# Layer 1's modulation products move out of layer 0's attention: eight into layer 0's routing, sixteen into layer 1's attention

## What was changed

Layer 1's 24 products leave layer 0's attention. Those of the first third (eight) are done in layer 0's routing, in the places of throw-away products; six throw-away products stay behind them, in another bank. Their pieces are loaded into ring slots ahead of the expert pieces that took these slots before, and the third is turned in layer 0's expert 1. The other sixteen are done in layer 1's attention, one every two steps, and the rows made from them are stored by GpSimd in layer 1.

```diff
-        ADA_LATER = [(0, 1), (0, 2), (1, 0), (1, 1), (1, 2)]
-        for n in range(8 * len(ADA_LATER)):
-            at = n if n < QKV_TURNS else QKV_TURNS + (n - QKV_TURNS) * 9 // 4
+        ada_due = [{}, {}]
+        for n in range(16):
+            for l, at in ((0, n), (1, 2 * n)):
+                third = 1 + n // 8
+                ada_due[l].setdefault(at, {})["products"] = (l, third, n % 8)
...
+            def ada_piece(l, third, k):
+                return load(w_ada[l, k * P:(k + 1) * P, third * 2048:(third + 1) * 2048], 2048)
...
 def attention(l, s, step):
-                    if l == 0:
-                        ada_hook(step)
+                    ada_hook(l, step)
...
 def project_and_route(l):
                 load_at_once(l)
+                ada = [ada_piece(1, 0, k) for k in range(KT)] if l == 0 else []
...
                 def turn_tokens(i):
-                    if i == last or l:
+                    if l:
                         throw_away(WARM_TURN)
+                    elif i == last:
+                        for k in (0, 1, 2):
+                            ada_products(1, 0, k, ada[k])
...
                 def score(i):
-                    if i == last or l:
+                    if l:
                         throw_away(WARM_SCORE)
+                    elif i == last:
+                        ada_products(1, 0, 3, ada[3])
...
-            def choose(l):
+            def choose(l, ada):
-                throw_away(WARM_CHOICE)
+                if l:
+                    throw_away(WARM_CHOICE)
+                else:
+                    ada_products(1, 0, 4, ada[4])
                 pe.wait_ge(aff_ready, l + 1)
...
-                throw_away(WARM_RANKS)
+                if l:
+                    throw_away(WARM_RANKS)
+                else:
+                    for k in (5, 6, 7):
+                        ada_products(1, 0, k, ada[k])
+                    throw_away(WARM_REST, TURN_BANK)
...
 def experts(l):
+                    if l == 0 and e == 1:
+                        ada_turn(1, 0)
```

More of the change, by code:

```diff
@@ L31 @@
 ADA_BANK, TURN_BANK = 7, 6
-WARM_TURN, WARM_SCORE, WARM_CHOICE, WARM_RANKS, WARM_ROWS, WARM_TOKENS = 7, 3, 6, 20, 4, 20
+WARM_TURN, WARM_SCORE, WARM_CHOICE, WARM_RANKS, WARM_ROWS, WARM_TOKENS, WARM_REST = 7, 3, 6, 20, 4, 20, 6
 GATE_COL = 1696
@@ L373, in unit_base @@
             return 32 * (2 * l + s) if l == 0 else 64
-        ADA_LATER = [(0, 1), (0, 2), (1, 0), (1, 1), (1, 2)]
         QKV_TURNS = 16
-        ada_due = {}
-        for n in range(8 * len(ADA_LATER)):
-            at = n if n < QKV_TURNS else QKV_TURNS + (n - QKV_TURNS) * 9 // 4
[L383 to L389, removed]
+        ada_due = [{}, {}]
[3 more added lines that the diff above has]
+                ada_due[l].setdefault(at, {})["products"] = (l, third, n % 8)
+                if n % 8 == 7:
+                    ada_due[l][at]["move"] = (l, third)
+                    ada_due[l].setdefault(at + 2, {})["turn"] = (l, third)
+                    if third == 2:
+                        ada_due[l].setdefault(at + 4, {})["rows"] = l
         def row_tiles(l):
@@ L533, in mm, with throw_away, ada_products @@
                 return nc.tensor.matmul(o, a, b, start=start, stop=stop, skip_group_check=True)
-            def throw_away(n):
+            def throw_away(n, bank=ADA_BANK):
                 for _ in range(n):
-                    mm(psum[:, ADA_BANK, 0:P], ident, ident)
-            def ada_products(l, third, k):
+                    mm(psum[:, bank, 0:P], ident, ident)
+            def ada_piece(l, third, k):
+                return load(w_ada[l, k * P:(k + 1) * P, third * 2048:(third + 1) * 2048], 2048)
+            def ada_products(l, third, k, n=None):
                 if k == 0:
                     begin(("ada", l, third), bank=ADA_BANK)
-                n, w = piece(w_ada[l, k * P:(k + 1) * P, third * 2048:(third + 1) * 2048], 2048)
+                if n is None:
+                    n = ada_piece(l, third, k)
+                pe.wait_ge(slot_filled[slot_of[n]], counts[n])
+                w = pieces[n]
                 for g in range(4):
@@ L603, in ada_rows, with ada_hook @@
                 end(nc.tensor.transpose(psum[0:96, b, 0:P], modcol[:, l, :, :].rearrange("p s c -> p (s c)"), ident), b)
-            def ada_hook(step):
-                due = ada_due.get(step, {})
+            def ada_hook(l, step):
+                due = ada_due[l].get(step, {})
                 if "turn" in due:
@@ L670, in qkv @@
                         if l == 0 and turns[0] < QKV_TURNS:
-                            ada_hook(turns[0])
+                            ada_hook(0, turns[0])
                             turns[0] += 1
@@ L906, in project_and_route @@
                 end(score(last), scores)
+                return ada
             def gather_rows(l, part, k0):
@@ L937, in choose @@
                 end(ins, b)
-                throw_away(WARM_ROWS)
+                throw_away(WARM_ROWS, ADA_BANK if l else TURN_BANK)
                 pe.wait_ge(onehot_ready, 2 * first_tile(l) + len(tiles(l)))
@@ L1095, in _ @@
                 x_transposes("hT", 0, t, (1, ), bank=FIRST_BANKS[t - 2])
-            step = QKV_TURNS
             for l in range(DEPTH):
@@ L1099, in _ @@
                 while l == 0 and turns[0] < QKV_TURNS:
-                    ada_hook(turns[0])
+                    ada_hook(0, turns[0])
                     turns[0] += 1
+                step = QKV_TURNS if l == 0 else 0
                 for s in streams(l):
@@ L1104, in _ @@
                 gates(l)
-                project_and_route(l)
-                choose(l)
+                choose(l, project_and_route(l))
                 experts(l)
@@ L1201, in _ @@
                 pool.dma_start(wr[:, :, :], w_router[l].rearrange("(k p) e -> p k e", p=P)).then_inc(router_in, 16)
-                if l == 0:
-                    store_rows(0)
+                store_rows(l)
                 filled(pool, ("T", l, 1, 31))
@@ L1210, in _ @@
                 norm_par(l, True)
-                if l == 0:
-                    store_rows(1)
         @block.scalar
@@ L1282, in qkv @@
                         if o == 0:
-                            act.wait_ge(mod_cols, 7)
+                            act.wait_ge(mod_cols, 5)
                         modulated("hT", l, t, SC1, SH1, (0, 1) if o < 2 else (0,))
@@ L1287, in qkv @@
                         if l == 0 and turns:
-                            ada_hook(turns - 1)
+                            ada_hook(0, turns - 1)
                         turns += 1
@@ L1432, in _ @@
                     for n in range(QKV_TURNS - 3, QKV_TURNS):
-                        ada_hook(n)
+                        ada_hook(0, n)
+                step = QKV_TURNS if l == 0 else 0
                 for s in streams(l):
@@ L1498, in _ @@
                 gathered(0)
+                if l == 0:
+                    ada_move(1, 0)
                 Wd = D * M // P
@@ L1917, in experts @@
                         mark(bank_drained[b])
+                    if l == 0 and e == 1:
+                        ada_columns(1, 0)
                     if e == RAISE_AT:
```

## The program it belongs to

```python
for l in range(DEPTH):                                   # DEPTH = 2
    last = l == DEPTH - 1
    mod   = silu(c)     @ w_ada[l] + b_ada[l]            # w_ada[l]: 1024 x 6144
    mod_c = silu(c_ctx) @ w_ada[l] + b_ada[l]
    sh1, sc1, g1, sh2, sc2, g2 = split(mod, 6)           # the same for mod_c
    h = x * (1 + sc1) + sh1                              # and the context tokens
    lat = project_heads(h, w_in[l], ...)
    y = mix_latent(lat, cts, ...)                        # attention A, B, C; gates; w_branch; w_out
    x = layer_norm(ALPHA * x + g1 * y, ln1_g[l], ln1_b[l])
    h = x * (1 + sc2) + sh2
    y = expert_choice_ffn(h, w_router[l], w_gate[l], w_up[l], w_down[l])
    x = layer_norm(ALPHA * x + g2 * y, ln2_g[l], ln2_b[l])
    # context tokens take the same steps in layer 0 only (not last)
```

## Where the time went without the edit

| what | value |
|---|---|
| time, median of 3 (lowest to highest) | 1745.07 us (1743.33 to 1748.67) |
| profiled execution: span | 1743.7 us |
| busy TensorE, VectorE, ScalarE | 1512.4, 507.1, 400.2 us |
| DMA | 522.71 MB, mean 300 GB/s |

### Profiler output for the unedited kernel

How to read it: one execution, slowest core, us unless ns; L and a number is a source line. 1 busy time by engine, 2 the same in 40 slices (tenths; PEclk the granted TensorE clock), 3 DMA queues, 4 the chain that set the end, 5 groups by cost and what they waited for, 6 DMA issues and landing times.

```text
span 1743.7 us, 23509 instructions
## 1 busy us (share of the span) xinstructions
PE 1512.4 (87%) x9968; PEld 832.1 (48%) x9968; DVE 507.1 (29%) x1002; ACT 400.2 (23%) x860; POOL 23.2 (1%) x47
## 2 busy tenths in 40 slices
PE   7999998999999998899888899899997667676764
PEld 3544346888885343433222375578863233332322
DVE  0243666434552000011010365765620000000003
ACT  1222676222321010200000142854320001000000
POOL 1000000000000000000000100000000000000000
PEclk9999999999999999999999999999997788877767
DMA  9644932323558999999999931056989999999995
GB/s 367 243 177 198 420 111 64 113 81 112 193 220 310 422 421 421 421 420 421 422 421 421 330 112 49 1 174 194 361 360 420 421 421 421 421 420 421 421 421 223
DMA packets 101510, 522.71 MB, mean 300 GB/s; under 512 B 11024, under 2 KB 13344, under 8 KB 47136
## 3 DMA queue, kind: packets, MB, share of 16 engines
q1 hardware_dynamic: 97712, 509.97, 73.3%
q0 software_dynamic: 3392, 10.85, 1.9%
q10 hardware_dynamic: 304, 0.40, 0.1%
HBM read 520.04 MB, written 1.15 MB: 299 GB/s over the span
## 4 chain that ended last, share of the span: by engine, by line
PE 58%; SPq 21%; DMA 14%; DVE 4%; ACT 1%; issue 1%; DVEq 0%; ACTq 0%
PE psum L533 54%; SPq L1121 21%; DMA ring<-in_w_down 7%; DMA ring<-in_w_up 5%; PE psum L618 4%; DMA A<-in_w_down 2%; DMA ring<-in_w_ada 1%; DVE X L1881 1%; ACT hT L1267 0%; DVE X L1774 0%; DVE X L1775 0%; DVE small L1744 0%; DVE PR L1763 0%; DVE small L1749 0%; DVE stats L1887 0%
## 5 line engine op out<-in xcount | busy, mean ns | idle before, releaser
L533 PE MATMUL psum<-ring,A 128*32 128x256 f32 (+1 forms) x1920 | 278.5, 548 | 76.2 <-DMA ring<-in_w_up 41.5
L533 PE MATMUL psum<-ring_r,h_hi 128*128 128x512 f32 x704 | 219.7, 394 | 6.9 <-DVE h_lo L1781 5.8
L533 PE MATMUL psum<-A 128*32 128x256 f32 (+5 forms) x1152 | 182.8, 534 | 33.9 <-DMA A<-in_w_up 17.8
L533 PEld LDWEIGHTS psum<-ring,A 128*32 128x32 f32 (+1 forms) x1920 | 89.1, 137 | 251.1 <-issue 105.7
L1915 DVE TENSOR_TENSOR W<-W,psum 128x512 f32<-128x512 f32 (+1 forms) x32 | 17.8, 555 | 542.0 <-PE psum L533 542.0
L533 PE MATMUL psum<-ring,PR 128*32 128x256 f32 (+1 forms) x1080 | 142.7, 493 | 36.8 <-DMA ring<-in_w_down 36.7
L533 PE MATMUL psum<-ring,hT 128*128 128x512 f32 (+3 forms) x512 | 162.9, 471 | 3.4 <-issue 1.3
L533 PE MATMUL psum<-ring_r,h_lo 128*128 128x512 f32 x384 | 150.7, 392 | 0.0
L533 PEld LDWEIGHTS psum<-ring_r,h_hi 128*128 128x128 f32 x704 | 133.1, 190 | 35.5 <-issue 6.6
L533 PEld LDWEIGHTS psum<-A 128*32 128x32 f32 (+3 forms) x1152 | 60.6, 143 | 123.8 <-issue 57.8
L533 PEld LDWEIGHTS psum<-ring,hT 128*128 128x128 f32 x512 | 85.1, 192 | 69.2 <-issue 66.9
(11 more groups left out here) (204 smaller groups left out, 1449.1 us busy)
## 6 DMA issues: line engine op xcount, KB each, us to landing
ring<-in_w_down SPq DMA_DIRECT2D x93, 1024.0 KB, 25.6
ring<-in_w_up SPq DMA_DIRECT2D x85, 1024.0 KB, 25.3
ring<-in_w_gate SPq DMA_DIRECT2D x80, 1024.0 KB, 25.3
ring<-in_w_ada SPq DMA_DIRECT2D x40, 1024.0 KB, 14.6
A<-in_w_up SPq DMA_DIRECT2D x40, 1024.0 KB, 26.0
A<-in_w_gate SPq DMA_DIRECT2D x38, 1024.0 KB, 26.3
ring<-in_w_in SPq DMA_DIRECT2D x36, 1024.0 KB, 5.2
A<-in_w_down SPq DMA_DIRECT2D x28, 1024.0 KB, 26.1
```

Of the source, the lines that this page charges most:

```text
L533: return nc.tensor.matmul(o, a, b, start=start, stop=stop, skip_group_check=True)
```

## Timing with the edit

New time over old: 1.0044, so close to no change.

| | before | changed |
|---|---|---|
| time, median | 1744.40 us | 1754.28 us (1750.50 to 1754.66) |
| ratio, with 95% interval | | 1.0044 (1.0029 to 1.0059), about 7.7 us slower (the medians lie 9.9 us apart) |
| span of the profiled execution | 1743.7 us | 1748.3 us |
| its own time | | 1750.5 us |

A forecast was written before the change was run, and what follows sets the result against it. The prediction took TensorE to set the pace in layer 0's attention, with little idle in layer 1's, and DMA to bound layer 0's experts. Its terms, -18 + 13 + 14 = +9 us, were taken as +7: 1752 us, range 1741 to 1762 us.

The forecast's parts named there:

- forecast 18 us: Layer 0's attention: 24 products and three turns leave, about 27 us of TensorE; 18 us gained, as ScalarE and VectorE soon bind.
- last correction: Whole kernel: sum of +9 us lowered to +7 us, as layer 0's gain may be nearer the full 27 us.
- the three forecast terms: Layer 0's attention -18 us, layer 0's experts +13 us, layer 1's attention +14 us.
- forecast 14 us: Layer 1's attention: 16 products, two turns and rows add about 19 us; TensorE is 88% busy, so 14 us lost.
- forecast 13 us: Layer 0's experts, DMA-bound: eight pieces ahead of expert pieces take 20 us, some 7 us hidden, 13 us lost.
- The other side: Layer 0's attention returns nearly 27 us, layer 1's products cost 8, DMA hides 10 of 20: 1736 us; chance of faster 0.13.
- The products in place of the throw-away ones: Layer 0's routing: the moved products replace throw-away work of about the same length.

## Review

### Why the prediction was right, and where its account was not

The prediction said 1752 us, 7 us slower, and 1754.28 us was measured, 7.7 us slower by the ratio 1.0044 (1.0029 to 1.0059). The main cause: layer 0's attention gave back 19.3 us, and 27.8 us were lost in two other places: 12.9 us in layer 0's experts, whose loads came later in a stage that the DMA bounds, and 14.9 us in layer 1's attention, where TensorE had little idle time. Both halves were run by themselves. With only the first third moved the kernel took 1751.95 us (ratio 1.0046), with only the other two thirds moved 1747.32 us (1.0012). The first half is most of the loss; the second is nearly an exchange.

**Layer 0's attention: forecast 18 us, 19.3 measured.** The prediction took 27 us of TensorE work away and held that ScalarE and VectorE would soon bind. For ScalarE that came true. TensorE's waits in this attention, before and then changed (us in total, times, longest), show waits for ScalarE's softmax that double once the products are gone, 0.4 us for VectorE, and none for a load:

```profile
PE psum L618 <- ACT PR L1374: 3.0, 3, 1.4
PE psum L533 <- ACT W L1388: 1.4, 2, 0.9
PE psum L533 <- ACT PR L1374: 1.0, 1, 1.0
```

```profile
PE psum L532 <- ACT PR L1391: 4.7, 10, 1.0
PE psum L623 <- ACT PR L1391: 3.8, 5, 1.4
PE psum L532 <- ACT W L1404: 2.2, 4, 0.9
PE psum L623 <- DVE PR L1780: 0.4, 1, 0.4
```

Over the whole stretch from the table load to layer 0's gates, before and then changed (length, then the busy us of TensorE; its idle time is the difference), TensorE's work fell by 25.4 us and its idle time rose by 6.1 us, which gives the 19.3:

```profile
40.66:279.62 238.96, 229.26 (x1233) 110.13 (x1232) 117.84 (x367) 111.01 (x322) 4.02 (x7) 1.00 0.58 219
```

```profile
37.41:257.07 219.66, 203.91 (x1019) 106.35 (x1019) 115.67 (x359) 107.83 (x317) 6.40 (x11) 1.00 0.36 130
```

The prediction's last correction, from +9 to +7 us because the gain might come nearer to 27, had little under it: the gain was 1.3 us above the 18. That +7 ended so near the measured 7.7 is in part luck: the three forecast terms add up to +8.5 us, and the 1.6 us less in the stage of the gates came from the clock (last section).

**Layer 1's attention: forecast 14 us, 14.9 measured.** The prediction said that sixteen products, two turns and the rows bring about 19 us and that a little of it hides. With twelve of the products cut short (9.8 us less on TensorE, all loads kept) layer 1 to its gates took 161.3 us in place of 168.0. So these 6.7 us are TensorE's time and not the loads. For the whole of the 14.9 us the busy time says the same: from layer 1's start to its gates, before and then changed, TensorE's work grows by 18.4 us and its idle time falls by 3.6 us (13.5 to 10.0), and in neither kernel does it wait for a load there.

```profile
989.02:1142.15 153.13, 139.61 (x744) 87.86 (x745) 99.59 (x246) 77.88 (x211) 6.93 (x12) 1.00 0.26 80
```

```profile
977.79:1145.79 168.00, 158.04 (x889) 90.28 (x890) 100.48 (x251) 80.06 (x215) 7.49 (x13) 1.00 0.48 168
```

**Layer 0's experts: forecast 13 us, 12.9 measured, but the account was wrong.** The prediction charged the bytes of eight pieces, 20 us at 423 GB/s, and hid 7 us in the DMA's idle time. If the bytes were the cause, making the pieces thin (64 KB each, in the same slots) would have given back nearly all of it. That kernel took 1748.49 us and gave back 5.0 us of the 12.9, in the stage from the end of the output projection to the last expert result. With one slot and one piece for all eight products, which frees seven slots beside the bytes, the kernel took 1743.29 us and the stage gave back 10.2 us. What accounts for both is which expert pieces were already issued when the output projection ended. Of 192, the kernel before had issued 10 by then, into slots that were free (the DMA was busy for half of the 53 us before that point); the changed kernel had issued 4, because modulation pieces held those slots. What is left to move behind this point, at 2.49 us for a piece (1.05 MB at 421 GB/s):

| kernel | pieces behind | more than before, x 2.49 us | stage longer by |
|---|---|---|---|
| before | 192 - 10 = 182 | | |
| changed | 192 - 4 + 3 = 191 | 22.4 us | 12.9 us |
| thin pieces | 192 - 4 = 188 | 14.9 us | 7.9 us |
| one slot | 192 - 9 = 183 | 2.5 us | 2.7 us |

(The 3 are modulation pieces that are themselves loaded behind this point; the five ahead of it cost their slots, not their bytes.) In the changed kernel and the one with thin pieces the stage grows by 9.5 and 7.0 us less than the pieces take. The idle time that can hide this is there in the kernel before: of the four windows from 5 us ahead of the first gather, the DMA's share (second last column) leaves 1.4 + 5.0 + 2.05 + 0.25 = 8.7 us, and the stretch from the end of the output projection to the first of them another 1.0 us. In the changed kernel the four windows leave none and the stretch ahead of them 0.8 us; with thin pieces it is none and 2.1 us. So 8.9 and 7.6 us of idle time were filled. The count is a reckoning that fits all four kernels to within a microsecond, and not a test of the slots alone.

```profile
525.96:530.96 5.00, 3.41 (x29) 2.99 (x27) 4.33 (x15) 0.00 (x0) 0.00 (x0) 1.00 0.72 239
530.96:535.96 5.00, 5.00 (x38) 4.31 (x40) 4.32 (x8) 2.43 (x7) 0.00 (x0) 1.00 0.00 0
535.96:540.96 5.00, 5.00 (x32) 2.76 (x30) 0.00 (x0) 0.84 (x3) 0.00 (x0) 1.00 0.59 210
540.96:545.96 5.00, 5.00 (x31) 2.64 (x28) 0.00 (x0) 1.25 (x4) 0.00 (x0) 1.00 0.95 351
```

```profile
500.29:505.29 5.00, 4.84 (x38) 2.89 (x31) 4.32 (x15) 0.00 (x0) 0.00 (x0) 0.91 1.02 366
505.29:510.29 5.00, 5.00 (x38) 4.31 (x40) 4.32 (x8) 2.43 (x7) 0.00 (x0) 1.00 1.00 362
510.29:515.29 5.00, 5.00 (x32) 2.76 (x30) 0.00 (x0) 0.84 (x3) 0.00 (x0) 1.00 1.03 429
515.29:520.29 5.00, 5.00 (x31) 2.64 (x28) 0.00 (x0) 1.25 (x4) 0.00 (x0) 1.00 1.01 416
```

So the term had the right size by luck: two errors of about 2.5 us cancelled, 22.4 us to move in place of 20, and 9.5 us hidden in place of 7. The full stream of this stage is 421 to 423 GB/s. The Trainium skill (HBM Reference, Specifications (TRN2)) gives about 425 GB/s for a core that streams alone; the trace agrees.

**The other side** (nearly all 27 us given back, and layer 1's products hidden but for 8 us, and 10 us of the DMA hidden) did not come. The gain was 19.3 us, the cost in layer 1 14.9 us, and the DMA hid 9.5 us, close to the 10, but of 22.4 us in place of 20. What it would take is hinted at by the kernel in which all eight products of the routing read one piece: it is 0.18% faster than before (ratio 0.9982, 0.9971 to 0.9993). It loads seven pieces less and does not compute the first third, so it is no version to use; whether one that loads them elsewhere would gain is not shown.

The products in place of the throw-away ones were all but free, as the prediction held: the kernel that keeps them and loads one piece takes 2.7 us more than the one before in this stage, and 2.5 us of that is one expert piece. A residue of 1.0 us in the rest of layer 1 was not looked into; over all the kernels this stage varies from 600.86 to 604.22 us.

### What to carry to other kernels

Ahead of a stage that the DMA bounds, count the loads that are issued before it begins: a slot that is held by something else there puts a full transfer (2.49 us a piece here) into the stage, even if that something is small or its own load falls into idle time; only idle time of the DMA behind that point takes some of it back (up to 9.5 us here). Work put where an engine has throw-away products to do is free for that engine only; ask what its operands displace in the ring. And moving work between two places where the same engine binds gains only by the difference in how much each place hides: here the sixteen products that went to layer 1's attention gave back 12.1 us when they alone were moved, and cost 14.9 to 16.5 us there.

### What was not expected of the hardware

The stage of layer 0's gates and output projection, the same instructions in all seven kernels, took from 227.4 to 230.3 us. The difference goes with the granted clock at its beginning (third last column; the levels are 2.4 GHz, 1.00, and 1.2 GHz, 0.50). In all seven TensorE was busy for 1.95 of the 5 us before, and had just waited 2.89 us for VectorE. In the first 5 us of the stage the mean clock was 1.00 in the three kernels with 227.4 us, 0.66 and 0.68 in the kernel before (229.0 us) and the one with two thirds moved (228.9 us), and 0.50 in the two with 230.3 us. These are the first 5 us behind the first gate product in the kernel before, in the changed one (with the 5 us ahead of it) and in the one with thin pieces:

```profile
279.62:284.62 5.00, 5.00 (x15) 3.95 (x16) 5.00 (x5) 5.00 (x6) 0.00 (x0) 0.66 0.57 221
```

```profile
252.07:257.07 5.00, 1.95 (x16) 1.29 (x17) 3.69 (x4) 2.82 (x4) 1.65 (x4) 1.00 0.80 206
257.07:262.07 5.00, 5.00 (x22) 4.14 (x23) 5.00 (x5) 5.00 (x6) 0.00 (x0) 1.00 0.54 216
```

```profile
258.81:263.81 5.00, 5.00 (x12) 3.94 (x13) 5.00 (x5) 5.00 (x6) 0.00 (x0) 0.50 0.57 226
```

So the 1.6 us that this stage gained in the changed kernel are not put down to the change: the kernel in which the routing's products read one piece shows the same 227.4 us, the ones with thin pieces and with short products in layer 1's attention 230.3, though all four have the same instructions up to this point. Why the clock fell in some and not in others is open.
